# Second one-hots of the first spread: four tokens on VectorE, two side by side, loaded as strided weights

**Profile.** How to read it: one execution, slowest core, us unless ns; L and a number is a source line. 1 busy time by engine, 2 the same in 40 slices (tenths; PEclk the granted TensorE clock), 3 DMA queues, 4 the chain that set the end, 5 groups by cost and what they waited for, 6 DMA issues and landing times.

```text
span 3475.6 us, 47962 instructions
## 1 busy us (share of the span) xinstructions
PE 3282.7 (94%) x16136; PEld 1948.2 (56%) x16136; DVE 2235.1 (64%) x4824; ACT 1208.7 (35%) x3233; POOL 846.0 (24%) x686
## 2 busy tenths in 40 slices
PE   8988998899999999978999999999889999999997
PEld 4444557656666666644445544445765666666664
DVE  1064498998788776773133400159899778877777
ACT  1141104896545550011011100110488645555001
POOL 0000033433343333330000000004343333333332
PEclk9998999999999999998999999999999999999998
DMA  4135226899999999991211022222699999999997
GB/s 152 73 121 206 85 85 233 350 408 398 413 409 414 398 402 416 423 377 69 77 68 55 33 76 85 73 85 85 255 357 413 389 412 404 415 397 402 417 418 325
DMA packets 129963, 927.40 MB, mean 267 GB/s; under 512 B 14848, under 2 KB 15744, under 8 KB 18208
## 3 DMA queue, kind: packets, MB, share of 16 engines
q0 software_dynamic: 73728, 536.90, 37.8%
q1 hardware_dynamic: 52416, 377.51, 27.4%
q10 hardware_dynamic: 3680, 11.36, 0.9%
HBM read 923.59 MB, written 2.12 MB: 266 GB/s over the span
## 4 chain that ended last, share of the span: by engine, by line
PE 63%; DMA 14%; DVE 11%; issue 9%; ACT 2%; DVEq 1%; POOL 1%; POOLq 0%; ACTq 0%
PE proj L540 19%; DMA ring<-in_experts,idx 14%; PE proj L788 14%; PE proj L532 11%; PE obk L779 8%; PE proj L713 4%; DVE xn L1592 3%; DVE ring L1575 3%; PE tps L742 3%; PE tps L496 1%; PE obk L873 1%; DVE hT L1620 1%; POOL ring L448 1%; ACT hT L1121 1%; DVE hT L1611 0%
## 5 line engine op out<-in xcount | busy, mean ns | idle before, releaser
L448 POOL DMA_INDIRECT ring<-in_experts,idx x512 | 695.6, 1359 | 1235.1 <-DVE xn L1592 1126.9
L788 PE MATMUL proj<-wring,hT 128*128 128x512 f32 x2048 | 956.3, 611 | 16.3 <-DVE hT L1634 13.9
L1575 DVE SCALAR_TENSOR_TENSOR ring<-ring,xn 128x1024 f32<-128x1024 f32 x512 | 608.5, 1221 | 169.7 <-DMA ring<-in_experts,idx 167.4
L779 PE MATMUL obk<-hT,wring 128*128 128x256 f32 x3072 | 694.2, 379 | 0.0
L779 PEld LDWEIGHTS obk<-hT,wring 128*128 128x128 f32 x3072 | 583.5, 190 | 159.5 <-issue 87.5
L1592 DVE SCALAR_TENSOR_TENSOR xn<-ring,coef,xn 128x1024 f32<-128x1024 f32 x512 | 628.7, 1280 | 20.1
L788 PEld LDWEIGHTS proj<-wring,hT 128*128 128x128 f32 x2048 | 379.8, 193 | 404.3 <-issue 380.1
L1112 ACT ACTIVATE hot<-iotab,away 128x128 bf16<-128x128 bf16 x1856 | 567.3, 391 | 0.1
L540 PE MATMUL proj<-hT,wring 128*128 128x512 f32 x1280 | 562.7, 598 | 3.3 <-ACT hT L967 2.4
L540 PEld LDWEIGHTS proj<-hT,wring 128*128 128x128 f32 x1280 | 244.0, 192 | 302.7 <-issue 300.3
L469 POOL TENSOR_TENSOR ring<-ring 128x2048 bf16<-128x2048 bf16 x14 | 56.9, 4061 | 1334.4 <-DVE ring L1535 1334.4
(11 more groups left out here) (263 smaller groups left out, 2092.0 us busy)
## 6 DMA issues: line engine op xcount, KB each, us to landing
wring<-in_slabs SPq DMA_DIRECT2D x356, 1024.0 KB
ring<-in_experts,idx POOLq DMA_INDIRECT x512
x_res<-in_x SPq DMA_DIRECT2D x4, 512.0 KB, 7.8
ring<-in_keys ACTq DMA_DIRECT2D x2, 1024.0 KB, 9.0
out<-x_res SPq DMA_DIRECT2D x4, 512.0 KB, 2.6
ring<-ada_rows ACTq DMA_DIRECT2D x1, 1536.0 KB, 8.0
ring<-in_norm_pre ACTq DMA_DIRECT2D x2, 512.0 KB, 10.0
ring<-ada_rows ACTq DMA_DIRECT2D x1, 1024.0 KB
```

The lines of the kernel that those rows point to most:

```text
L448: pool.indirect_dma_start(rows[:, r, :], None, d[f"experts{layer + 1}"], bass.IndirectOffsetOnAxis(idx[:, k, r:r + 1], 0)).then_inc(row[r] ...
L779: m = pe.matmul(obk[:, j % 2, 0:DT], wring[:, k, at + c * P:at + (c + 1) * P], hT[:, c, GB * P:T], start=(c == 0), stop=(c == DC - 1))
L788: m = pe.matmul(proj[:, 2 * b + c, :], coefs[:, b * P:(b + 1) * P], wring[:, k, at + c * 512:at + (c + 1) * 512], start=False, stop=False, ...
L1575: v.scalar_tensor_tensor(rows[:, r, 0:D], rows[:, r, 0:D], 1.0, xn[:, r % GB, :], ALU.mult, ALU.mult, accum_out=dots[:, r:r + 1]).then_inc ...
```

**Old kernel.**

| | before |
|---|---|
| Time, median of 3 (lowest to highest), us | 3480.16 (3477.84 to 3481.74) |
| Profiled execution: time, span, us | 3477.44, 3475.6 |
| TensorE matmul busy, us (share) | 3282.7 (94%) |
| VectorE busy, us (share) | 2235.1 (64%) |
| ScalarE busy, us (share) | 1208.7 (35%) |
| Second one-hots on VectorE (L1616), first spread, both layers | 64 of 128x384 bf16 |
| Absolute values on ScalarE (L1112), all spreads | 1856, mean 391 ns |

**Task.**

```python
def peer(h, wq, subkeys, u, v):
    ...
    e = jnp.take_along_axis(i1, ci // P_TOPK, axis=-1) * N_KEYS + jnp.take_along_axis(i2, ci % P_TOPK, axis=-1)
    g = jax.nn.softmax(sc, axis=-1)
    ...
    def block(args):
        hb, eb, gb = args
        ub = jnp.take(u, eb, axis=0)
        z = jnp.einsum('thkd,td->thk', ub, hb)
        a = (jax.nn.gelu(z.astype(jnp.float32)) * gb).astype(hb.dtype)
        return jnp.einsum('thk,thkd->td', a, jnp.take(v, eb, axis=0))
```

**Patch.** VectorE writes the second one-hots of four tokens instead of three, with the two tokens of a pair side by side for each key: the innermost dimension of all operands now has two elements next to each other. ScalarE writes the other four. The same memory is viewed in another order, so TensorE loads the weights of those four tokens with a step of two elements. The later spreads keep the old order.

```diff
-ON_DVE = 3
+ON_DVE = 4
...
         hot2 = sb("hot2", [P, 2, TG, NK], BF16)
+
+        paired2 = hot2.rearrange("p k (t u) n -> p k t (u n)", u=2).rearrange("p k t (n u) -> p k t n u", u=2)
...
-            def spread_group(grp, k):
+            def spread_group(grp, k, pairs=0):
...
-                        m = pe.matmul(tps[:, k, t * CK:(t + 1) * CK], hot2[:, k, t, :], hot1[:, c, k, t // 2, :, t % 2],
+                        m = pe.matmul(tps[:, k, t * CK:(t + 1) * CK], paired2[:, k, t // 2, :, t % 2] if t < pairs else hot2[:, k, t, :],
+                                      hot1[:, c, k, t // 2, :, t % 2],
                                       start=(c == 0), stop=(c == PARTS - 1))
...
-                    spread_group(g + layer * CHUNKS * SGROUPS, g % 2)
+                    spread_group(g + layer * CHUNKS * SGROUPS, g % 2, ON_DVE)
...
                 if both:
-                    some = [P, ON_DVE, NK]
-                    v.tensor_tensor(hot2[:, k, 0:ON_DVE, :], bcast(iotab[:, :], 1, some),
-                                    bcast(keys[:, 1, bass.ds(token, ON_DVE)], 2, some), ALU.is_equal)
+                    some = [P, ON_DVE // 2, NK, 2]
+                    v.tensor_tensor(paired2[:, k, 0:ON_DVE // 2, :, :], bcast(iota2[:, :, :], 1, some),
+                                    bcast(keys[:, 1, bass.ds(token, ON_DVE)].rearrange("p (t u) -> p t u", u=2), 2, some), ALU.is_equal)
```

**After the run.** The edit hardly moved the run time (-0.3%).

| | before | changed |
|---|---|---|
| Time, median (lowest to highest), 7 runs each, us | 3480.16 (3477.84 to 3481.74) | 3468.76 (3465.26 to 3471.77) |
| Profiled execution: time, span, us | 3477.44, 3475.6 | 3471.77, 3470.0 |

The kernel became 11.4 us faster: ratio 0.997, 95% interval 0.996 to 0.998. The same pair in a second session gave 3480.38 and 3466.33 us, ratio 0.9961 (0.9947 to 0.9975).

A forecast was written before the change was run, and what follows sets the result against it. The prediction took VectorE to bound the first spread: 64 x 0.135 = 8.6 us saved, less 1 us for transfers, gave 3472.5 us, range 3468 to 3481 us.

The forecast's parts named there:

- VectorE sets the pace of the first spread: First spread, both layers: VectorE fills 24.73 of 25 us, so a shorter compare saves 0.13 to 0.14 us per group.
- The compare's price: VectorE's compare in the first spread: 0.42 us for 512 paired elements, against 0.55 us for today's 384.
- ScalarE's relief: First spread: ScalarE loses one of five absolute-value passes and a fifth of the Relu; said to matter little, not the bound.
- the sum of 8.6 us: First spreads of both layers: 32 groups in each, 64 x 0.135 us saved on VectorE, nearly all moving the end.
- The 1 us set aside for the transfers: First spread: DMA share rises to about 0.96, a dot product may sometimes wait for its gathered row; 1 us taken off.
- The way to the other side: TensorE's strided weight loads at about 110 ns: 1.0 us more per group, about 3.5 us, end about 3512 us; slower 0.12.
- Loads only twice as dear: TensorE, first spread: doubling twelve strided loads adds 0.34 us to roughly 2.7 us per group, using VectorE's room, costing little.

**Why the prediction was right, and where its sum was short.**

**The bound and the main cause.** It was forecast that VectorE sets the pace of the first spread, so that a shorter compare shortens each group by as much. That held, and it is the main cause of the 11.4 us by which the time fell, to 3468.8 us where 3472.5 had been forecast. The compare went from 0.55 us for 384 unpaired elements to 0.42 us for 512 paired ones, the period of a group from 2.95 to 2.82 us, and the 62 steps between the compares of both layers became 8.6 us shorter. With the changed kernel's compare kept and a spare one of 0.14 us added behind it, the period was 2.96 us again and the kernel took 3476.9 us, against 3466.3 us for the changed kernel in the same session. With ScalarE as light and the fourth token on VectorE but not in pairs, the compare took 0.69 us, the period was 3.08 us, and the kernel took 3484.8 us, slower than the 3481.0 us of the kernel before beside it.

**The compare's price.** 0.42 us was read off a line through its two paired neighbours, 0.28 us for 256 elements and 0.55 us for 768. It measured 0.417. "VectorE: DVE Perf Modes" in the Trainium skill (What auto-detection actually checks) says that the engine takes its packed two-per-cycle mode if every tensor is 16-bit with step 1 or -1. By that rule the old compare, whose key operand repeats one value along the innermost dimension, misses the mode, and the trace agrees: 768 paired elements, six tokens instead of four, took 0.55 us, as long as 384 unpaired ones before.

**The step that missed: ScalarE's relief.** ScalarE lost one of its five absolute values and a fifth of the Relu per group; the prediction said that this "matters little because it was not the bound", and put it at nothing in its sum. For the groups this is so: with ScalarE's old load put back (five absolute values, Relu over 640) the period stayed at 2.82 us. At the end of each first spread it is not. There VectorE has no more groups to write, and ScalarE's last one-hots, its last copy and the next matmuls follow one upon another. From the last compare to the first dense matmul it was 5.4 and 5.5 us before, 3.9 us in both layers after, and 6.0 us in the first layer (6.1 in the second) with only ScalarE's old load put back; without the shorter compare but with the lighter ScalarE it was 4.0 us. That is 3.1 us over both layers, a term that the sum of 8.6 us lacked. With it the profile gives 11.7 us for the 11.4 measured. So close an agreement is in part luck: the interval of the measured ratio is 7 to 14 us, and the same pair in a second session was 14.1 us apart. The timeline of ScalarE and TensorE at that place, before and changed:

```profile
669.90 0.74 ACT L1116 ACTIVATE hot<-hot 128x640 bf16<-128x640 bf16 x1
...
670.74 0.75 PE L742 MATMUL tps<-hT,hot 128*128 128x32 bf16 x24 [0.19 <-issue]
...
672.54 0.38 ACT L1104 ACTIVATE ring<-tps 128x256 f32<-128x256 f32 x1 [1.35 <-PE tps L742]
...
673.61 0.70 PE L788 MATMUL proj<-wring,hT 128*128 128x512 f32 x1 [1.16 <-DVE hT L1626]
```

```profile
666.40 0.63 ACT L1119 ACTIVATE hot<-hot 128x512 bf16<-128x512 bf16 x1
...
667.18 0.75 PE L744 MATMUL tps<-hT,hot 128*128 128x32 bf16 x24
...
667.97 0.38 ACT L1107 ACTIVATE ring<-tps 128x256 f32<-128x256 f32 x1 [0.21 <-PE tps L744]
...
669.06 0.70 PE L791 MATMUL proj<-wring,hT 128*128 128x512 f32 x1 [0.17 <-DVE hT L1629]
```

Two parts can be seen. The last group's matmuls start 2.6 us after the last compare before (668.15 to 670.74) and 2.0 us after it now (665.22 to 667.18), since they wait for ScalarE's Relu, which ends at 670.64 and 667.03 us by its row, about 0.1 us before them; VectorE's part of that group ends 1.5 and 0.9 us before the Relu. And the last copy starts 1.05 us after those matmuls end by the trace before, 0.04 us now; why ScalarE was so late there was not settled. In every kernel that has this delay ScalarE also runs one instruction more per group, and whether its load or that longer program brings it was not tried apart.

**The 1 us set aside for the transfers was not needed.** The DMA engines' share was forecast to rise to about 0.96, and rose to 0.93 and 0.96. The shares of the kernel before were 0.91 and 0.92. The waits of the changed kernel between 600 and 664 us list none of VectorE for a gathered row, so the same rows still arrived in time:

```profile
POOL ring L450 <- DVE xn L1595: 25.8, 11, 4.5
ACT gelu L1102 <- DVE ring L1578: 13.3, 6, 2.2
PEld tps L744 <- DVE hT L1623: 7.8, 12, 1.1
PEld tps L744 <- issue: 6.0, 10, 1.0
PE tps L744 <- DVE hT L1623: 4.2, 6, 0.7
PE tps L744 <- issue: 3.3, 5, 0.7
POOL ring L450 <- issue: 1.8, 6, 0.3
```

**The way to the other side did not come.** A strided load four times as dear would have made TensorE the bound. One load took 96 ns in the median with none, 12 or 18 of 24 strided, and 24 of them 0.67 to 0.73 us. "TensorE: Matmul & The Clock Gate" in the Trainium skill (Weight-path perf modes) allows fast weight loads with packed or strided columns; the trace agrees for a stride of two bf16 elements. The prices that the prediction set on this way do not follow from its own terms, and no run put them to the test: 2.7 us per group on TensorE and 1.0 us more are 3.7 us and not 3.5, which makes the end about 3527 us and not 3512. Loads only twice as dear would have made 3.04 us, over the period of before, and so not cost "little".

**What stays open.** One kernel, with six tokens in pairs on VectorE, had VectorE's old period and ScalarE's light load and still took 3472.2 us, 8.7 us under the kernel before, where its first spreads were 3.0 us shorter. By time alone that looks as if the lighter ScalarE had made most of the gain; against it stand the kernel with the spare compare and the one with four tokens not in pairs, in which ScalarE was as light and VectorE's time per group was not shortened, at 3476.9 and 3484.8 us. The addresses of the six-token kernel, given to the kernel before, changed nothing (3480.1 against 3480.4 us). The period of the six-token kernel, too, followed VectorE (2.95 us), so this does not overturn the main cause, but it is not explained.

**What to carry to other kernels.**

On an engine that is full in a stage, price an operation by its start-to-start time and by how its operands lie: here 512 elements with neighbours side by side cost less than 384 that repeat one value innermost, so work could move onto the bound engine and shorten it. Ask then what reads the new layout, and look for a price there; TensorE's weight loads had none. An engine that is not the bound of a stage can still be on the path at its end, where the stage drains (here 1.5 us per layer), and that end has to be added to the sum.

**What the runs showed of the hardware that was not expected.**

TensorE's weight loads in bf16 with a step of two elements were as fast as packed ones (96 ns median each, 28 ns apart in a set of 24 that takes 0.67 us). VectorE's compare took as long for 768 elements with the two tokens of a pair side by side (0.55 us) as for 384 that repeat one value innermost; runs of two elements were enough. ScalarE's last copy behind the spread started late by the recorded end of the matmuls that it waits for in each kernel with five absolute values per group (1.05 to 1.09 us in the kernel before and in the one with other addresses, 1.53 us with the shorter compare), and within 0.1 us of it in those with four.
